# Attention scores of three head pairs from split queries and keys, and values ahead of transposes

### What does this kernel compute?

```python
def block(i):                                  # 128 queries against all keys
    qb = lax.dynamic_slice_in_dim(q, i * 128, 128, axis=2)
    sc = jnp.einsum('bhqd,bhkd->bhqk', qb, k).astype(jnp.float32) * scale
    sc = jnp.where(kpos[None, :] <= qpos[:, None], sc, -jnp.inf)
    p = jax.nn.softmax(sc, axis=-1).astype(v.dtype)
    return jnp.einsum('bhqk,bhkd->bhqd', p, v)
```

### Which lines change?

In the pairs after the first, queries and keys are split into a rounded high part and a rounded remainder, and each score product becomes three rounded products (high with high, high with low, low with high). ScalarE forms the high parts and VectorE the low parts, four rows of 1024 columns of each kind for each pair, in units 2 to 5, 11 to 14 and 20 to 23. The parts of a pair occupy four head places of each tile, so the loads of pairs two and three are issued later. In all pairs the diagonal block's product is joined to the piece before it. TensorE takes the values of unit u-1 ahead of the transposes of unit u, and VectorE evicts the outputs ahead of the next peaks.

```diff
@@ -1016,14 +1018,18 @@
                         rows2.products(pe, k)
 
 
+        def part_of(tile, p, hi=False):
+            a = 4 * (p % 2) + 2 * hi
+            return tile[0:QKD, a:a + 2]
+
         def load_pair(sp, p, one_by_one=False):
             two = slice(2 * p, 2 * p + 2)
             rows_q, rows_k = (qk_dram[:, a * SEQ:(a + 2) * SEQ].rearrange("p (h s) -> p h s", s=SEQ)
                               for a in (2 * p, HEADS + 2 * p))
-            sp.dma_start(qT[0:QKD, two], rows_q).then_inc(pair_in[p], 16)
+            sp.dma_start(part_of(qT, p), rows_q).then_inc(pair_in[p], 16)
             if one_by_one:
                 sp.wait_ge(pair_in[p], 16)
-            sp.dma_start(kT[0:QKD, two], rows_k).then_inc(pair_in[p], 16)
+            sp.dma_start(part_of(kT, p), rows_k).then_inc(pair_in[p], 16)
             if one_by_one:
                 sp.wait_ge(pair_in[p], 32)
             sp.dma_start(vv[:, :, two], v_dram.rearrange("p (t h n) -> p t h n", t=NT, n=N)[:, :, two])\
@@ -1858,8 +1864,8 @@
                 causalr = sb(st, "causalr", [P, P], f32r)
                 nmax = sb(st, "nmax", [P, HEADS * NT])
                 rsum = sb(st, "rsum", [P, HEADS * NT])
-                split_hi, split_lo, masks, s_mm, nm, e_s, rec, rb, tp_lo, tp_hi, tp_d, tp_a, av, o_ev, o_mul = sems(
-                    st, "split_hi", "split_lo", "masks", "s_mm", "nm", "e_s6", "rec6", "rb", "tp_lo", "tp_hi", "tp_d", "tp_a", "av", "o_ev", "o_mul")
+                pair_hi, pair_lo, split_hi, split_lo, masks, s_mm, nm, e_s, rec, rb, tp_lo, tp_hi, tp_d, tp_a, av, o_ev, o_mul = sems(
+                    st, "pair_hi", "pair_lo", "split_hi", "split_lo", "masks", "s_mm", "nm", "e_s6", "rec6", "rb", "tp_lo", "tp_hi", "tp_d", "tp_a", "av", "o_ev", "o_mul")
 
 
                 units = []
@@ -1880,6 +1886,10 @@
                 ends = [[m for m, (p, i) in enumerate(pairs) if where[2 * p + 1, i][0] == u] for u in range(NU)]
                 index = {pair: m for m, pair in enumerate(pairs)}
 
+                NP = NU // (HEADS // 2)
+                PARTS = [(t, r, h) for h in range(2) for t, r in ((qT, qT_r), (kT, kT_r))]
+                pair_splits = {NP * (p - 1) + 2 + n: (p, n) for p in range(1, HEADS // 2) for n in range(4)}
+
                 def users(u):
                     return max(index[h // 2, i] for h, i, o in units[u])
 
@@ -1889,8 +1899,7 @@
                 with nc.Block() as block:
                     @block.sync
                     def _(sp):
-                        for p in range(1, HEADS // 2):
-                            load_pair(sp, p)
+                        load_pair(sp, 1)
                         gate_weights(sp, 0, 0)
                         for j in range(KD // PIECE):
                             rows = slice(PIECE * j, PIECE * (j + 1))
@@ -1899,28 +1908,41 @@
                         for br in range(2):
                             gate_weights(sp, 1, br)
                         for p in range(HEADS // 2):
+                            if p + 2 < HEADS // 2:
+                                sp.wait_ge(s_mm, first[NP * (p + 1)])
+                                load_pair(sp, p + 2)
                             sp.wait_ge(o_mul, NT * (p + 1))
                             sp.dma_start(yv_dram[:, p * SEQ:(p + 1) * SEQ], YTM[:, p]).then_inc(v_kept, 16)
 
                     @block.tensor
                     def _(pe):
                         def scores(u):
-                            if u % (NU // 4) == 0:
-                                pe.wait_ge(pair_in[u // (NU // 4)], 48)
+                            if u % NP == 0:
+                                pe.wait_ge(pair_in[u // NP], 48)
+                                if u:
+                                    pe.wait_ge(pair_lo, 4 * (u // NP))
                             if u >= 2:
                                 pe.wait_ge(e_s, first[u - 1])
+
+                            def product(out, p, h, i, at, to):
+                                rows, cols = slice(i * P, (i + 1) * P), slice(at, to)
+                                if p == 0:
+                                    return nc.tensor.matmul(out, part_of(qT, p)[:, h, rows], part_of(kT, p)[:, h, cols],
+                                                            start=True, stop=False, skip_group_check=True)
+                                q, k = ([part_of(r, p, high)[:, h, x] for high in (True, False)]
+                                        for r, x in ((qT_r, rows), (kT_r, cols)))
+                                for n, (w, m) in enumerate(((q[0], k[0]), (q[0], k[1]), (q[1], k[0]))):
+                                    nc.tensor.matmul(out, w, m, start=(n == 0), stop=False, skip_group_check=True)
                             for h, i, o in units[u]:
-                                q = qT[0:QKD, h, i * P:(i + 1) * P]
-                                kT_ = kT[0:QKD, h]
-                                at, end = o * P, (o + i) * P
+                                at, end = o * P, (o + i + 1) * P
                                 while at < end:
                                     to = min(end, (at // 512 + 1) * 512)
-                                    nc.tensor.matmul(ps[:, 2 * (u % 2) + at // 512, at % 512:at % 512 + to - at], q,
-                                                     kT_[:, at - o * P:to - o * P], start=True, stop=True)
+                                    bank = 2 * (u % 2) + at // 512
+                                    product(ps[:, bank, at % 512:at % 512 + to - at], h // 2, h % 2, i,
+                                            at - o * P, to - o * P)
                                     at = to
-                                diag = ps[:, 2 * (u % 2) + end // 512, end % 512:end % 512 + P]
-                                nc.tensor.matmul(diag, q, kT_[:, i * P:(i + 1) * P], start=True, stop=False)
-                                nc.tensor.matmul(diag, identr[:], causalr[:], start=False, stop=True).then_inc(s_mm, 1)
+                                nc.tensor.matmul(ps[:, bank, (end - P) % 512:(end - P) % 512 + P], identr[:], causalr[:],
+                                                 start=False, stop=True, skip_group_check=True).then_inc(s_mm, 1)
 
                         def turn(u):
                             pe.wait_ge(e_s, first[u + 1])
@@ -1954,10 +1976,10 @@
                         for u in range(NU):
                             if u + 1 < NU:
                                 scores(u + 1)
-                            turn(u)
                             if u:
                                 for m in ends[u - 1]:
                                     values(m)
+                            turn(u)
                         for m in ends[NU - 1]:
                             values(m)
 
@@ -2002,6 +2024,13 @@
                             else:
                                 act.wait_ge(h_in7[k // PIECE], 16)
                                 high_part(hh[:, k], hraw[:, 1, k]).then_inc(split_hi, 1)
+                        def pair_high(p, n):
+                            t, r, h = PARTS[n]
+                            act.wait_ge(pair_in[p], 48)
+                            if p >= 2 and n == 0:
+                                act.wait_ge(s_mm, first[NP * (p - 1)])
+                            high_part(part_of(r, p, True)[:, h], part_of(t, p)[:, h]).then_inc(pair_hi, 1)
+
                         nc.scalar.activation(identr[:], C("ident"), ACT.Copy).then_inc(masks, 1)
                         nc.scalar.activation(causalr[:], C("causal"), ACT.Copy).then_inc(masks, 1)
                         exponentials(0)
@@ -2013,6 +2042,8 @@
                                .then_inc(tp_a, 1)
                             if u + 1 < NU:
                                 exponentials(u + 1)
+                            if u in pair_splits:
+                                pair_high(*pair_splits[u])
                             if 0 <= u - SPLIT_AT < len(SPLITS):
                                 split_high(u - SPLIT_AT)
 
@@ -2045,6 +2076,12 @@
                             else:
                                 low_part(hl[:, k], hraw[:, 1, k], hh[:, k]).then_inc(split_lo, 1)
 
+                        def pair_low(p, n):
+                            t, r, h = PARTS[n]
+                            dve.wait_ge(pair_hi, 4 * (p - 1) + n + 1)
+                            low_part(part_of(r, p)[:, h], part_of(t, p)[:, h], part_of(r, p, True)[:, h])\
+                              .then_inc(pair_lo, 1)
+
                         def out_rows(m):
                             dve.wait_ge(av, m + 1)
                             if m >= 2:
@@ -2052,14 +2089,16 @@
                             nc.vector.tensor_copy(ob[:, m % 2], ps[:, 6 + m % 2, 0:2 * P]).then_inc(o_ev, 1)
                         peaks(0)
                         for u in range(NU):
+                            if u >= 2:
+                                for m in ends[u - 2]:
```

(8 more changed lines are left out.)

### What does the profiler show before the change?

The page is one execution under the profiler, slowest core; times in us unless marked ns, Lnnn a source line. Parts: engine busy times, 40 slices in busy tenths (PEclk is TensorE's granted clock), DMA queues, the critical chain, the costliest instruction groups (busy, mean ns, idle before and its releaser), DMA issues. The chain is left out here.

```text
span 1532.6 us, 32881 instructions
## 1 busy us (share of the span) xinstructions
PE 1393.5 (91%) x14309; PEld 995.1 (65%) x14309; DVE 762.6 (50%) x1127; ACT 496.8 (32%) x908; POOL 312.4 (20%) x327
## 2 busy tenths in 40 slices
PE   3799999976999999799989999999996699999996
PEld 0587777743899999577767888787885333333332
DVE  0654767657667665554557544656355512211111
ACT  1542323343344434444444444413211111111110
POOL 0001212112655653011110000000000123333233
PEclk7799999997999999899999999999997699999998
DMA  9941222352000000680003111614226999999992
GB/s 360 309 143 47 65 74 67 92 171 114 4 4 4 4 11 4 169 272 15 15 15 151 56 55 62 241 41 150 102 83 241 359 345 392 377 404 381 393 371 56
DMA packets 82124, 238.20 MB, mean 155 GB/s; under 512 B 12216, under 2 KB 45496, under 8 KB 65216
## 3 DMA queue, kind: packets, MB, share of 16 engines
q1 hardware_dynamic: 71040, 219.31, 38.4%
q0 software_dynamic: 10944, 16.82, 4.5%
HBM read 207.74 MB, written 51.40 MB: 169 GB/s over the span
## 5 line engine op out<-in xcount | busy, mean ns | idle before, releaser
L2958 PE MATMUL ps<-gu,xT 128*32 128x512 f32 x1296 | 178.5, 610 | 5.5 <-DMA gu<-w_e_up 4.8
L3174 DVE TENSOR_TENSOR sg<-sg,ps 128x256 f32<-128x256 f32 x25 | 10.5, 421 | 207.4 <-ACT sg L3044 207.4
L2958 PEld LDWEIGHTS ps<-gu,xT 128*32 128x32 f32 x1296 | 46.9, 112 | 99.2 <-issue 95.5
L2845 POOL DMA_INDIRECT out<-YTM,home x48 | 75.2, 1566 | 168.3 <-DVE YTM L3183 161.0
L351 PE MATMUL ps<-hh,wr_h 128*128 128x512 f32 x224 | 93.1, 416 | 0.6 <-DVE wr_l L347 0.6
L352 PE MATMUL ps<-hl,wr_h 128*128 128x512 f32 x224 | 88.4, 395 | 0.0
L353 PE MATMUL ps<-hh,wr_l 128*128 128x512 f32 x224 | 88.4, 395 | 0.0
L2976 PE MATMUL ps<-dn,hidT 128*32 128x512 f32 x648 | 86.7, 592 | 0.5 <-ACT hidT L3048 0.5
L2025 DVE TENSOR_REDUCE nmax<-ps 128x1 f32<-128x896 f32 (+4 forms) x64 | 45.9, 753 | 71.1 <-PE ps L1923 70.6
L2863 POOL MEMSET xg<- 128x3072 f32 x1 | 2.7, 2658 | 366.2 <-PE ps L2350 366.2
L1408 DVE TENSOR_TENSOR inverses<-inverses,ps 128x512 f32<-128x512 f32 (+1 forms) x80 | 50.0, 631 | 52.8 <-PE ps L1631 52.4
(11 more groups left out here) (439 smaller groups left out, 3448.3 us busy)
## 6 DMA issues: line engine op xcount, KB each, us to landing
gu<-w_e_gate SPq DMA_DIRECT2D x29, 1024.0 KB, 17.5
gu<-w_e_up SPq DMA_DIRECT2D x29, 1024.0 KB, 22.9
dn<-w_e_down SPq DMA_DIRECT2D x29, 1024.0 KB, 17.1
wbuf<-w_ada SPq DMA_DIRECT2D x16, 1024.0 KB, 12.1
wbuf<-w_ada SPq DMA_DIRECT2D x16, 512.0 KB, 5.6
wraws<-w_gates SPq DMA_DIRECT2D x16, 512.0 KB, 4.7
wr<-w_rwkv SPq DMA_DIRECT2D x14, 512.0 KB, 3.3
qk_cols<-YTM SPq DMA_DIRECT2D x8, 768.0 KB, 5.4
```

Source lines behind the costliest of these rows:

```text
L2845: pool.indirect_dma_start(out=out[0], out_offset=bass.IndirectOffsetOnAxis(ap=col.bitcast(u32), axis=0), in_=yo[:, buf], in_offset=None, b ...
L2958: last = nc.tensor.matmul(ps[part, GB[b]], xT[:, b, k, part], gu[expert(m, c_) % WB][:, :, k], start=(k == 0), stop=(k == KD - 1))
```

### How long did it take before?

| | before |
|---|---|
| time, median of 3 runs | 1536.52 us |
| the profiled execution, its own time | 1534.47 us |
| its span | 1532.6 us |
| TensorE busy in the span | 1393.5 us, 91% |
| VectorE busy | 762.6 us, 50% |
| ScalarE busy | 496.8 us, 32% |
| score products, the off-diagonal ones (L1918) | 64.1 us, x160 |
| TensorE busy from 700 to 720 us | 19.78 us of 20.00 |
| TensorE busy from 760 to 780 us | 17.31 us of 20.00 |

### Faster or slower?

Run time went up by 1.1%.

The changed kernel takes 1552.62 us, the median of 4 runs (1550.43 to 1554.94), where the kernel before takes 1535.61 beside it. The ratio is 1.0107, with a 95% interval of 1.0083 to 1.013: slower by about 17 us. The profiled execution took 1554.94 us, its span is 1553.1.

A forecast was written before the change was run, and what follows sets the result against it. TensorE was taken to bound the attention stage. At most 9 us from cheaper scores stood against 7 us for twelve splittings, offset by gains of 3.5 and 1.5 us: sum +2 us, less if idle time went, so 1537 us, between 1528 and 1545.

The forecast's parts named there:

- no measurable difference: Whole kernel: time within half a per cent of before, chance 0.65, against 0.18 for faster and 0.17 for slower.
- What bounds the stage: Attention stage, about 640 to 808 us: TensorE, busy some nine tenths of the time, bounds it, ScalarE and VectorE close behind.
- Cheaper scores: Attention score products: three rounded products replace four-pass ones, about 0.35 us less in each of 27 units, at most 9 us.
- The twelve splittings: Units 2 to 5, 11 to 14, 20 to 23: splitting adds 0.6 us in each of twelve units, 7 us.
- the moved eviction: Splitting units in attention: with VectorE's eviction moved ahead, two units take an estimated 10.1 us, where 10.64 was seen.
- the six units that split already: Later attention units with existing splittings: 1.5 us gained, the loop hiding most of TensorE's gain.
- the units that split nothing: The 13 units of the last three pairs without any split: 0.25 to 0.3 us gained in each, 3.5 us.
- All 9 us coming through: Attention stage: reordering removes idle time in all units and splittings hide behind TensorE, giving 1527 us; chance for faster 0.18.
- The opposite: Attention split units: the loop slows them by a whole microsecond, giving 1545 us; chance for slower 0.17.

### Why was the prediction wrong?

The forecast was 1537 us, between 1528 and 1545, and no measurable difference as the likeliest case. Measured were 1552.62 us, 1.1% slower.

- **What bounds the stage.** The forecast had TensorE bound it, busy nine tenths of the time, with ScalarE and VectorE close behind in a loop of peaks, exponentials and transposed copies. That was so before (TensorE busy 93% of the stage). In the changed kernel it was busy 85%, at a lower clock, and the loop set the pace. All of the difference arises in the attention: its stage is 20.7 us longer, and the profiled spans differ by 20.5.
- **Cheaper scores** were put at about 0.35 us in each of 27 units, at most 9 us. Three rounded products in place of one full-precision product do save that in a unit of one query block (0.36 us, 1.54 against 1.90), but in four of a pair's nine units only some 0.15, which makes an estimated 7 us in all. With the products alone, in the orders of before and without the splittings, the kernel took 1534.1 us against 1536.03, 1.9 us less. The units that split for the next phase took 2.9 us more there than before: TensorE waited a little longer and then ran near half clock (0.53 and 0.61 granted in two stretches of 4 us). Units 7 to 25 gained only 2.7; why not more was not shown.
- **The twelve splittings** were put at 7 us. With TensorE and VectorE in the orders of before, they cost 7.6 us (1541.7 us with them, 1534.1 without). That the two agree is in part luck: the 7 us already counted on the moved eviction, which neither of these kernels has, and without it the kernel before itself gives more: two splitting units took 10.64 us there against 8.81 without a split, 0.9 us a unit, 11 in all.
- **The step that failed is the price of a splitting unit in the new order.** The forecast took the moved eviction to shorten two splitting units from 10.64 to 10.1 us, and counted a gain of 1.5 us in the six units that split already. Its sum was 7 us for the new splittings, less 3.5 in the units that split nothing, less these 1.5. Measured were 16.4 us more in the stretches with new splittings, 6.5 less in those without any, and 11.2 more in the stretch of the six old ones. The moved eviction does help: with TensorE in the order of before it is worth 3.1 us. But what TensorE's own move (the values of a unit ahead of the next transposes) does in a splitting unit was not worked out. In a splitting unit VectorE first waits for ScalarE's high part, then forms the low part, and only then finds peaks, copies the transposes and takes the reciprocals. With the values ahead, TensorE needs those reciprocals before it may start the next transposes, and ScalarE, which still has to copy these, comes late with its next high part. Two splitting units took 12.2 and 12.7 us in the second pair (10.7 and 11.1 in the third), and the stretch of the six old splittings went from 28.5 to 39.7 us instead of becoming shorter.
- **The main cause** of the 17 us is this pairing: VectorE stands still for ScalarE's high parts, and TensorE now takes the values, which need VectorE's reciprocals, ahead of the next transposes. With TensorE's order alone put back, the kernel took 1538.6 us. With TensorE's order kept, but VectorE's low parts formed one unit later so that it did not stand still for the high parts, it took 1527.5, 25.1 us less, at the same work. TensorE's wait for the spread reciprocals went from 20.3 to 5.3 us. The two new orders alone, with no new splitting, took 1538.3, and the products with the orders but without the twelve splittings 1535.9: neither part makes the loss without the other. What TensorE's move brings once the waits are gone was not measured.
- **The clock** was left out of the forecast. In the stage the mean grant fell from 1.00 to 0.94, which withholds 10.6 us of full clock. It is not the rounded products as such: with them and the low parts one unit later it was 1.00. It went roughly with TensorE's idle time in the stage, 26.5 us in the changed kernel, 9.1 with the low parts later and 11.2 before, though not strictly: the orders alone had 10.9 us idle at 0.98. So it belongs to the same cause and makes it larger. How much of the 17 us is idle time and how much is clock was not measured apart; idle time rose by 15.3 us, and the cheaper products stand against both.
- **The two other outcomes that were named.** All 9 us coming through, with the splittings hidden behind TensorE, was to give 1527 us; the kernel with the low parts one unit later has that time (1527.5). The opposite, a loop slowed by a whole microsecond in each splitting unit, 1545 us, pointed the right way. It did not name TensorE's wait for the reciprocals, and it was half the size: it left out the six old splitting units, where 11.2 us of the loss arose.

### What carries over to other kernels?

Before moving a consumer ahead in one engine's program, list what it waits for in the slowest units, not in the mean one. Everything behind it inherits that wait, and if one of the waits comes from an engine that itself waits for what now stands behind, the whole loop grows. An idle stretch inside an engine's program (here VectorE standing for the other half of a two-engine job) can be removed by issuing the second half one step later. That costs no work, and here it brought 25 us where the change had lost 17.

### What did the runs show of the hardware that was not expected?

Idle time of two microseconds and more on TensorE was followed by half clock for most of 4 us in some places and by none in others: after 2.06 us idle the grants of two windows of 2 us were 0.58 and 0.56; in the kernel before the grant stayed at 1.00 behind 2.33 us. One wait too long can thus be paid twice. With the rounded products alone, in the orders of before, a wait in that same place was 0.35 us longer and the grant behind it fell to 0.53 and 0.61; that stretch of six units took 31.4 us against 28.5 before, though its products were cheaper. What decides between the two cases was not measured.

GpSimd's copy of the reciprocals to 128 columns takes 0.29 us in the changed kernel, every time. With the low parts one unit later, ten of the 32 came to run beside VectorE's subtraction of two SBUF tiles, and each of those took 1.21 to 1.27 us, as long as the subtraction's 1.20. The Trainium skill, GPSIMD Engine Reference, section "Specifications", states that GpSimd shares its SBUF interfaces with VectorE and contends with instructions of two SBUF inputs; by that rule, the trace agrees. It is part of the 5.3 us that TensorE still waits for the spread reciprocals there.
